# A 31-tap depthwise convolution: all taps as narrow matmuls on shifted copies of 32 channels, in place of VectorE and full-width diagonal matmuls

## What was changed

`u` is padded to 288 columns for each sequence. For each chunk, 16 DMAs issued by ScalarE copy `u` from SBUF to SBUF: for strip i (32 channels) and shift j (0 to 3), 32 partitions with 2x284 elements go to partitions 32j to 32j+31 of `strips`. A matmul over the 128 partitions then sums four taps of 32 channels; 8 such matmuls give the 31 taps (the 32nd is zero), and the four strips write to four column tiles of one bank. VectorE builds each chunk's stationary matrices with one multiply of 128x1024. `strips` has four buffers; chunks 0 to 3 are copied during the products `pa` and `pg` of the second half, and chunks 4 to 7 each when a buffer is free. ScalarE evacuates all eight chunks with the bias.

```diff
-PADDED = S + 2 * CONV_PAD
+PADDED, SHIFTED = S + 32, S + 28
+STRIP = 32
...
-                       y=tiles(st, "y", KD, T2), yh=halves(st, "yh", KD, T2),
-                       diag=tiles(st, "diag", 2, 4 * P))
+                       y=tiles(st, "y", KD, T2), diag=tiles(st, "diag", 2, 32 * STRIP))
+        inner = ExitStack()
+        self.cv["strips"] = tile(inner, "strips", 4 * 8 * SHIFTED).rearrange("p (b i s t) -> p b i s t", b=4, i=4, s=2)
+        inner.close()
+        self.cv["yh"] = halves(st, "yh", KD, T2)
...
-DW_DVE = ((0, 1), (2, 3), (4,))
-DW_PE = (5, 6, 7)
-DW_GROUP = 4
...
-        for n in DW_PE:
+        for n in range(KD):
             bank = take(("dw", n))
-            pe.wait_ge(*k.mix_dve.at(("glu", n // 4)))
-            for j0 in range(0, CONV_W, DW_GROUP):
-                i = DW_PE.index(n) * -(-CONV_W // DW_GROUP) + j0 // DW_GROUP
-                pe.wait_ge(*k.mix_act.at(("diag", i)))
-                for j in range(j0, min(j0 + DW_GROUP, CONV_W)):
-                    ins = nc.tensor.matmul(bank.rearrange("p (s t) -> p s t", s=2),
-                                           c["diag"][:, i % 2, (j - j0) * P:(j - j0 + 1) * P],
-                                           c["u"][:, n, :, j:j + S], start=(j == 0), stop=(j == CONV_W - 1))
-                ins.then_inc(*k.mix_pe.up(("diag", i), *([("dw", n)] if j0 + DW_GROUP >= CONV_W else [])))
-            fill(2, ("dw", n))
+            pe.wait_ge(*k.mix_dve.at(("diag", n)))
+            pe.wait_ge(*k.strips_in[n % 4].at(n))
+            for r in range(8):
+                for i in range(4):
+                    col = (4 * r + i) * STRIP
+                    ins = nc.tensor.matmul(
+                        bank[STRIP * i:STRIP * i + STRIP, :].rearrange("p (s t) -> p s t", s=2),
+                        c["diag"][:, n % 2, col:col + STRIP], c["strips"][:, n % 4, i, :, 4 * r:4 * r + S],
+                        start=(r == 0), stop=(r == 7))
+            ins.then_inc(*k.mix_pe.up(("dw", n)))
+            fill(1, ("dw", n))
         bank = take("mean")
-        order = (5, 6, 7, 0, 1, 2, 3, 4)
-        for i, n in enumerate(order):
-            pe.wait_ge(*(k.mix_act if n in DW_PE else k.mix_dve).at(("y", n)))
-            ins = nc.tensor.matmul(bank, k.ones, c["y"][:, n, :], start=(i == 0), stop=(i == KD - 1))
+        for n in range(KD):
+            pe.wait_ge(*k.mix_act.at(("y", n)))
+            ins = nc.tensor.matmul(bank, k.ones, c["y"][:, n, :], start=(n == 0), stop=(n == KD - 1))
...
+        def shifted(*tiles):
+
+            for n in tiles:
+                act.wait_ge(*k.mix_dve.at(("glu", n // 4)))
+                if n >= 4:
+                    act.wait_ge(*k.mix_pe.at(("dw", n - 4)))
+                for i in range(4):
+                    for j in range(4):
+                        nc.scalar.dma_start(c["strips"][STRIP * j:STRIP * j + STRIP, n % 4, i, :, :],
+                                            c["u"][STRIP * i:STRIP * i + STRIP, n, :, j:j + SHIFTED]).then_inc(
+                            *k.strips_in[n % 4].up(*([n] if i == j == 3 else []), by=16))
...
-            product("conv_w_pw1", evac_a)
+            product("conv_w_pw1", evac_a, mid={2: lambda: shifted(0, 1), 3: lambda: shifted(2, 3)} if half else None)
             product("conv_w_pw1", evac_gate)
             sigmoid(k.scr_t[:, 0:4 * T2], 1.0, k.mix_dve.at(("glu bounded", half)), ("glu", half))
-        for n in DW_PE:
-            for j0 in range(0, CONV_W, DW_GROUP):
-                i = DW_PE.index(n) * -(-CONV_W // DW_GROUP) + j0 // DW_GROUP
-                if i > 1:
-                    act.wait_ge(*k.mix_pe.at(("diag", i - 2)))
-                for j in range(j0, min(j0 + DW_GROUP, CONV_W)):
-                    ins = nc.scalar.activation(c["diag"][:, i % 2, (j - j0) * P:(j - j0 + 1) * P], k.ident, ACT.Copy,
-                                               scale=k.vec("w_dw", j * KD + n))
-                ins.then_inc(*k.mix_act.up(("diag", i)))
+        for n in range(KD):
             act.wait_ge(*k.mix_pe.at(("dw", n)))
             nc.scalar.activation(c["y"][:, n, :], k.banks.of(("dw", n)), ACT.Identity, bias=k.vec("b_dw", n)).then_inc(
                 *k.mix_act.up(("y", n)))
             k.banks.give(("dw", n), k.mix_act.now())
...
+            if n < 4:
+                shifted(n + 4)
...
-        def depthwise(chunks, j0, j1):
-            for j in range(j0, min(j1, CONV_W)):
-                for n in chunks:
-                    out = c["y"][:, n, :].rearrange("p (s t) -> p s t", s=2)
-                    event = ("y", n) if j == CONV_W - 1 else ("dw", n, j)
-                    if j == 0:
-                        dve.wait_ge(*k.mix_dve.at(("glu", n // 4)))
-                        nc.vector.tensor_scalar(out, c["u"][:, n, :, 0:S], k.vec("w_dw", n), k.vec("b_dw", n), ALU.mult,
-                                                ALU.add).then_inc(*k.mix_dve.up(event))
-                    else:
-                        dve.wait_ge(*k.mix_dve.at(("dw", n, j - 1)))
-                        nc.vector.scalar_tensor_tensor(out=out, in0=c["u"][:, n, :, j:j + S],
-                                                       scalar=k.vec("w_dw", j * KD + n), in1=out, op0=ALU.mult,
-                                                       op1=ALU.add).then_inc(*k.mix_dve.up(event))
+        def diagonals(n):
+
+            if n > 1:
+                dve.wait_ge(*k.mix_pe.at(("dw", n - 2)))
+            taps = k.vec("w_dw", 32 * n, 32).unsqueeze(2).to_broadcast([P, 32, STRIP])
+            nc.vector.tensor_tensor(c["diag"][:, n % 2, :].rearrange("p (r c) -> p r c", c=STRIP),
+                                    k.con("ident32").unsqueeze(1).to_broadcast([P, 32, STRIP]), taps,
+                                    ALU.mult).then_inc(*k.mix_dve.up(("diag", n)))
 
         product("conv_w_pw1")
         product("conv_w_pw1")
         glu_bounded(0)
         p = begin_product("conv_w_pw1")
-        group(p, 0, mid={0: lambda: glu(0), 1: lambda: depthwise((0, 1), 0, 3), 2: lambda: depthwise((0, 1), 3, 6),
-                         3: lambda: depthwise((0, 1), 6, 9)})
-        p = begin_product("conv_w_pw1")
-        group(p, 0, mid={i: lambda i=i: depthwise((0, 1), 9 + 3 * i, 12 + 3 * i) for i in range(4)})
+        group(p, 0, mid={1: lambda: glu(0), 3: lambda: (diagonals(0), diagonals(1))})
+        product("conv_w_pw1")
         glu_bounded(1)
-        depthwise((0, 1), 21, 27)
         glu(1)
-        depthwise((0, 1), 27, CONV_W)
-        mod_add(("dw", 5))
-        depthwise((2, 3), 0, CONV_W)
-        mod_add(("dw", 6))
-        depthwise((4,), 0, CONV_W)
-        mod_add(("dw", 7))
+        for n in range(KD):
+            if n + 2 < KD:
+                diagonals(n + 2)
+            mod_add(("dw", n))
```

More of the change, by code:

```diff
@@ L54 @@
     ("g_norm_mix", LAYERS2 * KD), ("g_norm_mlp", LAYERS2 * KD), ("b_mod", LAYERS2 * 6 * KD),
-    ("gla_b_g", 2 * 2 * GLA_HEADS), ("gla_g_head", 2 * 2), ("b_pw1", 2 * KD), ("w_dw", CONV_W * KD), ("b_dw", KD),
+    ("gla_b_g", 2 * 2 * GLA_HEADS), ("gla_g_head", 2 * 2), ("b_pw1", 2 * KD), ("w_dw", 32 * KD), ("b_dw", KD),
     ("ln_g", KD), ("ln_b", KD), ("b_pw2", KD), ("g_q", 1), ("g_k", 1), ("c", 2 * KD), ("a_log", DN_HEADS), ("dt_bias", DN_HEADS)])
@@ L61 @@
 CON, NCON = spans([("ident", P), ("ones", P), ("head_ones", P), ("causal", P), ("upto", P), ("rope_swap", P),
-                   ("eps", 1), ("one", 1),
+                   ("ident32", STRIP), ("eps", 1), ("one", 1),
                    ("level", P * len(INV_LEVELS)), ("gla_mask", 2 * GLA_C), ("restart", T2), ("cos", S), ("sin", S),
@@ L97, in shape_constants @@
     put("pool_inv", np.concatenate([1.0 / np.minimum(tok + 1.0, w) for w in POOL_WINDOWS])[None, :])
+    put("ident32", (i[:, None] % STRIP) == np.arange(STRIP)[None, :])
     put("eps", EPS)
@@ L363, in __init__ @@
         self.raw_in, self.bg_in, self.x_in = signals("raw_in", NRAW), signals("bg_in", NBG), signals("x_in", 4)
+        self.strips_in = signals("strips_in", 4)
         (self.con_in, self.vec_in, self.mem_in, self.ctx_in, self.pool_w_in, self.pool_inv_in, self.sgu_w_in,
@@ L375, in __init__ @@
             signal(n) for n in ("evac_dve", "norm_dve", "mod_dve", "att_dve", "mix_dve"))
-        self.every = [s for s in (*self.raw_in, *self.bg_in, *self.x_in, self.con_in, self.vec_in, self.mem_in,
+        self.every = [s for s in (*self.raw_in, *self.strips_in, *self.bg_in, *self.x_in, self.con_in, self.vec_in, self.mem_in,
                                   self.ctx_in, self.pool_w_in, self.pool_inv_in, self.sgu_w_in, self.row_in,
@@ L2722 @@
                       ("gla_b_g", "gla_b_g_2"), ("gla_g_head", "gla_g_head_2"), ("b_pw1", "conv_b_pw1_2"),
-                      ("w_dw", "conv_w_dw_2"), ("b_dw", "conv_b_dw_2"), ("ln_g", "conv_ln_g_2"),
+                      ("b_dw", "conv_b_dw_2"), ("ln_g", "conv_ln_g_2"),
                       ("ln_b", "conv_ln_b_2"), ("b_pw2", "conv_b_pw2_2")):
         put(name, cols(a[src]))
```

(2 more changed lines are left out.)

## The program it belongs to

```python
def conformer_conv(h, w_pw1, b_pw1, w_dw, b_dw, ln_g, ln_b, w_pw2, b_pw2):
    z = h @ w_pw1 + b_pw1
    a, gt = jnp.split(z, 2, axis=-1)
    u = a * jax.nn.sigmoid(gt)
    u = lax.conv_general_dilated(u, w_dw[:, None, :], window_strides=(1,),
                                 padding=[(CONV_PAD, CONV_PAD)],
                                 dimension_numbers=('NWC', 'WIO', 'NWC'),
                                 feature_group_count=D_MODEL) + b_dw
    u = jax.nn.silu(layer_norm(u, ln_g, ln_b))
    return u @ w_pw2 + b_pw2
```

## Where the time went without the edit

| what | before |
|---|---|
| median of 3 runs (range) | 3501.92 us (3501.22 to 3509.1) |
| profiled execution: time, span | 3504.32 us, 3502.7 us |
| PE busy, share of the span | 3187.5 us, 91% |
| DVE busy | 1855.9 us, 53% |
| ACT busy | 1480.5 us, 42% |
| mean granted TensorE clock | 0.959 |
| queue q1: packets, bytes, share of 16 engines | 278912, 428.80 MB, 39.6% |

### Profiler output for the unedited kernel

The page is one execution under the profiler, slowest core; times in us unless marked ns, Lnnn a source line. Parts: engine busy times, 40 slices in busy tenths (PEclk is TensorE's granted clock), DMA queues, the critical chain, the costliest instruction groups (busy, mean ns, idle before and its releaser), DMA issues. The chain is left out here.

```text
span 3502.7 us, 45916 instructions
## 1 busy us (share of the span) xinstructions
PE 3187.5 (91%) x19092; PEld 2586.3 (74%) x19092; DVE 1855.9 (53%) x3108; ACT 1480.5 (42%) x2404; POOL 0.2 (0%) x4
## 2 busy tenths in 40 slices
PE   7899987699997998999998799999988999978899
PEld 5789976588995666777774367777746788855799
DVE  5648766355865655423357743343464434366655
ACT  5446555154655443313243533232464323253544
POOL 0000000000000000000000000000000000000000
PEclk9999989999998999999999899999999999989899
DMA  6565553256553213444431134444243233231365
GB/s 218 169 206 168 178 159 113 73 175 198 175 168 110 65 61 97 128 137 132 133 96 36 54 114 135 130 134 131 76 145 115 90 96 97 78 95 37 118 184 156
DMA packets 281727, 436.19 MB, mean 125 GB/s; under 512 B 14672, under 2 KB 125520, under 8 KB 281520
## 3 DMA queue, kind: packets, MB, share of 16 engines
q1 hardware_dynamic: 278912, 428.80, 39.6%
q10 hardware_dynamic: 2608, 4.46, 0.4%
HBM read 432.16 MB, written 1.05 MB: 124 GB/s over the span
## 5 line engine op out<-in xcount | busy, mean ns | idle before, releaser
L1736 DVE TENSOR_TENSOR wlo_t<-raw_t,whi_t 128x1024 fp32r<-128x1024 f32 (+2 forms) x640 | 753.0, 1187 | 1190.7 <-ACT whi_t L1086 1190.2
L1086 ACT ACTIVATE whi_t<-raw_t 128x1024 fp32r<-128x1024 f32 (+2 forms) x640 | 652.3, 1027 | 1235.8 <-PE bank L661 1170.9
L659 PE MATMUL bank<-xn_hi,whi_t 128*128 128x256 f32 (+1 forms) x2720 | 923.9, 340 | 85.4 <-DVE wlo_t L1736 29.8
L661 PE MATMUL bank<-xn_hi,wlo_t 128*128 128x256 f32 (+1 forms) x2720 | 904.8, 333 | 0.0
L660 PE MATMUL bank<-xn_lo,whi_t 128*128 128x256 f32 (+1 forms) x2720 | 904.7, 333 | 0.0
L659 PEld LDWEIGHTS bank<-xn_hi,whi_t 128*128 128x128 f32 x2720 | 524.7, 193 | 174.7 <-issue 61.9
L660 PEld LDWEIGHTS bank<-xn_lo,whi_t 128*128 128x128 f32 x2720 | 525.3, 193 | 48.5 <-issue 2.2
L661 PEld LDWEIGHTS bank<-xn_hi,wlo_t 128*128 128x128 f32 x2720 | 524.3, 193 | 49.2
L659 PE MATMUL bank<-mlp_hi,whi_t 128*128 128x512 f32 (+1 forms) x1024 | 375.4, 367 | 0.0
L661 PE MATMUL bank<-mlp_hi,wlo_t 128*128 128x512 f32 (+1 forms) x1024 | 371.5, 363 | 0.0
L660 PE MATMUL bank<-mlp_lo,whi_t 128*128 128x512 f32 (+1 forms) x1024 | 371.4, 363 | 0.0
(11 more groups left out here) (407 smaller groups left out, 4181.6 us busy)
## 6 DMA issues: line engine op xcount, KB each, us to landing
bg_t<-in_w_mod SPq DMA_DIRECT2D x192, 512.0 KB, 3.8
raw_t<-in_w_mlp_in SPq DMA_DIRECT2D x128, 512.0 KB, 3.7
raw_t<-in_w_mlp_out SPq DMA_DIRECT2D x128, 512.0 KB, 4.2
raw_t<-in_ffn_w_up SPq DMA_DIRECT2D x80, 512.0 KB, 4.4
raw_t<-in_gla_w_in SPq DMA_DIRECT2D x48, 512.0 KB, 3.8
raw_t<-in_ffn_w_down SPq DMA_DIRECT2D x44, 512.0 KB, 4.7
raw_t<-in_xattn_wkv SPq DMA_DIRECT2D x32, 512.0 KB, 4.5
raw_t<-in_od_w_in SPq DMA_DIRECT2D x24, 512.0 KB, 3.9
```

Source lines behind the costliest of these rows:

```text
L659: nc.tensor.matmul(out, hi[:, kk - k0, col], x_hi, start=start, stop=False)
L661: ins = nc.tensor.matmul(out, lo[:, kk - k0, col], x_hi, start=False, stop=stop)
L1086: nc.scalar.activation(k.pair[s % NPAIR][0][:, 0:size], k.raw[s % NRAW][:, 0:size], ACT.Copy).then_inc(*k.w_hi.up(s))
L1736: nc.vector.tensor_tensor(lo, k.raw[s % NRAW][:, 0:size], hi.bitcast(F32), ALU.subtract).then_inc(*k.w_lo.up(s))
```

## Expected

The prediction took TensorE's 104.6 us between the last product matmul and the mean as the bound; shortened to 63 us, it gains 41 us, less 3 us for ScalarE's copies, giving 3464 us, range 3452 to 3486.

## On the chip

Run time went up by 0.61%.

The changed kernel takes 3525.64 us (median; 3523.76 to 3527.92), the kernel before, measured beside it, 3503.3 us. The ratio is 1.0061 (95% interval 1.0044 to 1.0079): slower by about 22 us, where a time of 3464 us, a gain, was forecast.

The account below looks back on a forecast made before the run.

Parts of the forecast that it names:

- TensorE's stretch: From the last product matmul to the mean, 1855.4 to 1960: 104.6 us, to become 61 to 73, most likely 63.
- Eight chunks with their fills: Narrow matmuls of the depthwise convolution: eight chunks at 57 to 69 us, plus 4 us for eight fills of eight records.
- The four column tiles run at once: In the narrow matmuls, four column tiles were to run together: 112 ns a record against 446 full-width, 7.1 us a chunk.
- The price of an issue: On ScalarE, each copy's issue was priced at 368 ns, as for 512 KB; 64 during the products hold ScalarE 24 us.
- What a hold costs TensorE: In the products, where ScalarE must cut slabs two ahead, TensorE may stand 0 to 10 us; 3 us counted.
- The 16 issues for each later chunk: ScalarE's 16 copy issues for a chunk take 5.9 us, inside TensorE's 7.7 us a chunk.
- The way to a slower kernel: Issues hold ScalarE about 1 us each, products stand some 50 us, last four chunks take 16 each: about 3550 us; slower 0.07.

## Afterwards

### Why the prediction was wrong

The main cause: ScalarE issues the 128 copies itself, each issue takes it 0.65 us from one to the next, and it is also the engine that evacuates the banks and cuts the weights that TensorE needs. While it issued 64 copies for 41.9 us, TensorE stood 29.7 us for a bank, and while it issued blocks of 16, TensorE stood another 15.3 us for rows of the modulation. Three runs with the weight tiles at the addresses of the kernel before show it. With the copies issued by ScalarE the kernel took 3509.9 us. With the same 128 copies issued by SyncE, behind the loads that ScalarE needs, it took 3473.2 us, 28 us less than the kernel before. With the copies left out (the narrow matmuls then read `u` itself without its shifts, which is not the convolution but the same work for TensorE) it took 3455.1 us. So 37 of the 55 us that the copies cost go to the engine and the place of their issue; of the 18 that are left, 12.0 are waits for the modulation's weights, whose loads then stand behind copies in SyncE's queue. The copies on ScalarE ate up the gain of the narrow matmuls and 7 us more (3509.9 against 3503.0); the other 16 of the 22 us lost come from the addresses of the weight tiles, the last of the points.

Point by point:

- That TensorE's stretch is what counts, and that the narrow matmuls would shorten it: right. Eight chunks with their fills were put at 61 to 73 us, likeliest 63; without copies they took 60.5 us (1854.4 to 1914.9), 7.1 us of matmuls each, and the kernel was 46 us faster than before, where 41 had been counted ahead of the price of the copies. The four column tiles run at once, as the modulation's matmuls had shown: 110 ns for a record of 512 columns, against 446 ns for one of full width. The Trainium skill, "TensorEngine Tiling (Array Packing)", Theoretical Speedup, gives up to four times for a dimension of 32, and the trace agrees (446 / 110 = 4.05; the granted clock was 0.97 for the former, 1.00 for the latter).
- The price of an issue: wrong, and the step that failed first. The prediction took 368 ns, from weight loads of 512 KB by SyncE, for a copy of 71 KB, and expected ScalarE to be held for 24 us by 64 of them. They held it for 41.9 us. The size of a DMA did not give the price downwards: the small copy took 618 ns on ScalarE's queue and 597 ns on SyncE's.
- What a hold costs TensorE: wrong too, and by more. The prediction counted 3 us, since slabs are cut two ahead. But the banks are the nearer limit: of the seven that the products share, four were full of `pa`, the first of the pair of products, and waited to be emptied by the same engine; TensorE filled the other three with `pg`, the second, and stood. With the copies in 48 larger DMAs, ScalarE was held for 23.3 us, just what had been expected, and TensorE stood 12.1 us. So even the expected hold would have cost four times the 3 us.
- The 16 issues for each later chunk, put at 5.9 us and so inside TensorE's 7.7 us a chunk: wrong. They take 10.3 to 11.4 us, more than a chunk, and where ScalarE takes the modulation's rows out of their bank, it does so behind them. From the first narrow matmul to the mean the changed kernel takes 80.5 us (1895.3 to 1975.8) against 60.5 without copies.
- The way to a slower kernel that the prediction named, an issue of about 1 us with TensorE standing for some 50 us in the products and 16 us for each of the last four chunks, is the mechanism that occurred, at about two thirds of its price (0.65 us, 29.7 us and 10.3 to 11.4 us); a slower kernel had been given a chance of 0.07.
- Not seen at all: the 40 new columns of constants move the weight tiles by 160 bytes, and the matmuls with 512 columns of `xn`, the input of many of the products, then start every 234 ns and not every 229. The kernel before with 40 unused columns and no other change took 3519.1 us against 3503.0.

The sum closes. From the kernel without copies (3455.1 us) the copies on ScalarE add 55 us (3509.9), and the addresses add 16 (3525.6). Of the 55 us, the traces place 51.5 between ScalarE's first evacuation of `pg` and the mean, where the kernel with the copies took 160.0 us and the one without took 108.5: 30.5 are TensorE's stop in the products, 2 are products that run slower behind it, and 19 are in the chunks (15.2 of waits for the modulation's rows, the rest at a granted clock of 0.89). The 3 us that are left are within the scatter of the runs: the four without copies took 3449.8 to 3463.4 us.

Of the clock the traces show this: without copies, where TensorE never stood between the products and the mean, it was 1.00. In the changed kernel it was 0.56 in the 30 us in which TensorE stood, and the matmuls behind the stop started every 0.43 us for some 6 us, then every 0.23 us: the lower of the two levels, 1.2 GHz, then the upper, 2.4 GHz.

The Trainium skill, "DMA: Bandwidth & Descriptors", Issuing engines are not separate DMA queues, says that starting DMAs on several engines saves only the sequencer's time for starting them, "which is usually small relative to the DMA itself". Here it is not small: 618 ns of issue beside 2.1 us from issue to landing, and 41.9 us for a block of 64. The copies themselves went alike from either engine: 2.1 us from issue to landing in both (medians), and 64 issues lasted 41.9 us on ScalarE, one cut of a slab between them, and 42.5 us on SyncE.

### What to carry to other kernels

Price many small DMAs by their number, in the time of the engine that issues them, and ask what else this engine owes to the critical one: evacuations of banks first, since here the banks ran out sooner than the weights. A queue with nothing urgent behind the copies is the place for them; moved to SyncE ahead of weight loads that ScalarE needed at once, they only moved the wait (3504.5 us), and behind these loads they gained. When constants grow, compare the pace of unchanged matmuls in both traces before any time is put down to the change itself.

### What the runs showed of the hardware

- An issue on ScalarE's queue took 618 ns for 71 KB of 64 rows between two places of SBUF, 597 ns on SyncE's; a load of 512 KB from HBM had taken 368 ns. From one to the next it was 0.65 us, for copies of 142 KB 0.72 us, and for copies of 284 KB 1.46 us, with the 16 DMA engines busy all the time (a share of 0.96 to 1.09, against 0.59 with copies of 71 KB; loads of weights are in both).
- The pace of back-to-back matmuls can depend on where the operands lie. With the weight tiles 160 bytes further on and the moving operand `xn` where it was, 229 ns became 234 ns, and back with the address. The products of `mlp`, whose tiles moved too, kept 227 ns, and the matmuls with 256 columns of `xn` kept their time. That the distance or the alignment of the two reads is the reason was not tried: only one offset was run.
